# Sample attention scores: one fp32 product a position replaced by two one-pass products of split keys

## The chip, the cores and the metric

One core of one Trainium2 chip runs the whole program. The metric is the device time of one execution in microseconds (us). Engines: TensorE (PE; PEld is its weight load), VectorE (DVE), ScalarE (ACT), GpSimd (POOL), and SyncE (SP), which issues most transfers.

## The reference, cut to what matters

The model is one step of a 2-layer hybrid decoder, for a prompt of 1024 tokens and for 8 samples with 4096 past tokens each. The change lies in the sample's sparse attention (4 heads of 64), where the past's keys come from paged cache rows. Per sample:

```python
part_a = jnp.einsum('bnjcd,cjde->bnce', rows, cmp_w[:, :CMP_STRIDE])      # 16 past tokens -> one compressed row
part_b = jnp.einsum('bnjcd,cjde->bnce', rows, cmp_w[:, CMP_STRIDE:])
kv_cmp = part_a[:, :-1] + part_b[:, 1:] + pe_term
s_c = einsum('bqhd,bnd->bhqn', qb, kv_cmp[:, :, 0]) * scale + bias         # compressed scores
imp = jnp.einsum('bhqn,nj->bqj', _masked_softmax(s_c, ...), overlap)       # importance of the 64-token blocks
top_s, top_i = lax.top_k(score, topk)                                      # 16 blocks
s_s = einsum('bqhd,bqkjd->bhqkj', qb, sel[..., 0, :]) * scale + bias       # scores of the chosen blocks
o = g0 * o_c + g1 * softmax(s_s) @ v_s + g2 * o_w                          # o_w: window of 512
```

All of it is float32, and the choice of blocks depends on the scores.

## The kernel before, in words

The stage is the function nsa_sample, run once a layer (twice in all). A sample's 4096 past rows are two halves (T = 0, 1) of 128 partitions by 16 positions j, each row with compressed key, compressed value, selected key, selected value. GpSimd loads a half with an indirect DMA (`load`), and copies its two keys into a staging tile of [128, 16, 128] (`stage`, L3066); from the third sample on each iteration is stage, stage, load, load, and a load waits for the values of an earlier sample (semaphore s_pv).

For each sample bb there are four groups n = 4 bb + jg of four positions (QTR = 4):

- keys(n) on PE: eight 128x128 transposes, one PSUM bank for each half (banks 2 (n%2) + T); keys(n) on ACT: two copies of 128x512 into kT (ring of 4; semaphore kT).
- scores(n) on PE (L3109): four fp32 matmuls with 72 stationary columns of wall (8 with the key's compression weights folded into the query, for both parts of a compressed row; the rest hold the query of 4 heads shifted by position), 256 moving columns, summed over 16 positions in bank 4 + bb%2.

When a sample's four groups are done: score_rows (ACT) copies the rows to SBUF, turn_scores (PE) transposes them back, and DVE reads them in take (L3376, L3378; semaphore s_read). Then the chain of the sample c_ = bb - 1 runs while PE scores sample bb. PE's order in group jg of sample bb:

- each group: keys(n+1), scores(n).
- jg 0: turn_scores ahead of scores, cmp_rows after (waits for s_read and for the preceding sample's result).
- jg 2: importance (waits for DVE's imp) ahead of scores; turn_choice (sel), half of cmp_values (L3148), spread after.
- jg 3: turn_max ahead of scores; send_max (L3164), the other half of cmp_values, values (L3169), turn_values (L3177) after.

DVE's order for a sample: take, weights of two samples on (L3369, L3370; fills wall), cmp_softmax (L3383 to L3391; c_max goes to ACT for the exponential, c_exp comes back), choose (L3395 to L3403; top 16), mask (L3412, L3413), shift (L3417 to L3420), out, value_cols. Most DVE operations go through `link`, which waits for the operation just issued to be done before the next.

In sample 0 PE runs the window attention (`window(i)`) between the score groups in place of a chain; after sample 7 the chain runs alone. The setup (query, weights) is in the same tile as kT; it is done before the first keys.

Every engine runs its instructions in the order written; a wait stops what is behind it.

Of the kernel before, what the change touches and what calls it, by code (L numbers as in the profile page):

```python
# [15 lines left out]
F32 = mybir.dt.float32  # L16
# [2926 lines left out]
def nsa_sample(kit, env, io, l, ahead):  # L2943
# [5 lines left out]
    s0 = PADROWS + SEQ  # L2949
    MS = 72  # L2950
    QTR = 4
    with ExitStack() as c:
        def sb(name, shape, dt=F32):
# [3 lines left out]
        idx = sb("e_idx", [P, 2 * NB], I32)  # L2957
        kT = sb("e_kT", [P, 4, 4, 2, P])
        w2 = sb("e_w2", [P, 16, HD])
        wq = sb("e_wq", [HD, NB, 16, 2 * H])  # L2960
        wall = sb("e_wall", [P, 2, 16 * MS + MS])
        qbd = sb("e_qbd", [P, NB, 2, H])
# [5 lines left out]
        ng = sb("e_ng", [H, NB, 3])  # L2968
        srow = sb("e_srow", [MS, 256])
        ss = sb("e_ss", [P, NB, NSLOT, H])  # L2970
        sw = sb("e_sw", [P, NB, WSLOT, H])
        sc = sb("e_sc", [P, 2, 2, H])
        scm = sb("e_scm", [H, 256])
        pcp = sb("e_pcp", [H, 257])
# [12 lines left out]
        yb = sb("e_yb", [H, NB, HD])  # L2987
        y = sb("e_y", [H, NB, HD])
        AHEAD = 2

# [8 lines left out]
        wT = last[:, 2048:3072].rearrange("p (a n) -> p a n", a=16)  # L2999
        flat_kT = kT[:].rearrange("p a j t n -> p (a j t n)")  # L3000
        wk = flat_kT[0:HD, 0:2048].rearrange("p (q n) -> p q n", q=32)
        qq = flat_kT[0:NB, 2048:2560].rearrange("p (h r d) -> p h r d", h=H, r=2)
        prod = flat_kT[0:HD, 2048:3072].rearrange("p (r b j h) -> p r b j h", r=2, b=NB, j=16)
        zq = flat_kT[0:NB, 3072:3724]
        per = flat_kT[0:32, 3724:3852]
        pev_in = flat_kT[0:16, 3852:3980]
        wst = stg[:, 1].rearrange("p t j n -> p (t j n)")[:, 0:NB * 256].rearrange("p (b n) -> p b n", b=NB)
# [7 lines left out]
        with nc.Block() as b:  # L3015
# [275 lines left out]
            def _(act):  # L3291
                def keys(n):
                    for T in range(2):
                        act.wait_ge(S("k_turned"), 2 * n + T + 1)
                        if n >= 4 and T == 0:
                            act.wait_ge(S("k_used"), n - 3)
                        A.activation(kT[:, n % 4, :, T, :], ps[:, 2 * (n % 2) + T, :].rearrange("p (j n) -> p j n", j=4),
                                     ACT.Copy).then_inc(S("kT"), 1)
# [62 lines left out]
            def _(dve):  # L3361
                link = Link(dve, S("v"))

                def weights(bb):

                    if bb >= 2:
                        dve.wait_ge(S("k_used"), QTR * (bb - 1))
                    w3 = wall[:, bb % 2]
                    link(V.tensor_copy(w3[0:HD, 0:16 * MS].rearrange("p (j c) -> p j c", c=MS)[:, :, 0:2 * H], wq[:, bb]))  # L3369
                    link(V.tensor_copy(w3[HD:P, 8:8 + 16 * (MS + H)].rearrange("p (j c) -> p j c", c=MS + H)[:, :, 0:H],  # L3370
                                       qbd[HD:P, bb, 1, :].unsqueeze(1).to_broadcast([HD, 16, H])), S("wall"))

                def take(bb):
                    dve.wait_ge(S("s_turned"), bb + 1)
                    t3 = ps[:, 4 + bb % 2, 0:2 * MS].rearrange("p (t c) -> p t c", t=2)
                    link(V.tensor_tensor(ss[:, bb, 0:32, :].rearrange("p (t j) h -> p t (j h)", t=2), t3[:, :, 2 * H:MS],  # L3376
                                         tabs.slc[:].rearrange("p (t j) h -> p t (j h)", t=2), ALU.add))
                    link(V.tensor_tensor(sc[:].rearrange("p r t h -> p t r h"), t3[:, :, 0:2 * H].rearrange("p t (r h) -> p t r h", r=2),  # L3378
                                         qpe[:, bb].unsqueeze(1).to_broadcast([P, 2, 2, H]), ALU.add), S("s_read"))

                def cmp_softmax(bb):
# [4 lines left out]
                    link(V.memset(cand[:], 1.0e30))  # L3386
                    dve.wait_ge(S("c_exp"), bb + 1)
                    link(V.reciprocal(st[0:H, 3:4], st[0:H, 2:3]))
# [48 lines left out]
                def window(i):  # L3437
# [12 lines left out]
                    if i == 3:  # L3450
# [14 lines left out]
                                     0.125, None, ALU.mult), S("qq"))  # L3465
                link(V.memset(wall[:], 0.0))
                dve.wait_ge(S("q_turned"), 1)
# [154 lines left out]
```

## Time and profile before

| | us |
|---|---|
| median of 3 runs | 4122.63 (4120.8 to 4123.36) |
| profiled execution, first to last instruction (its own time) | 4111.3 |
| what the median has over that span | 11.3 |
| PE busy, DVE busy, ACT busy, POOL busy in it | 3677.8, 1908.6, 1260.1, 411.4 |
| first to last reading of scores (L3376), layer 0, layer 1 | 146.97, 145.50 |

The busy times are of the whole program, in which this stage is a small part; the stage's own are in the rows below. A busy PE isn't PE at its peak: matmuls overlap, and their ends are modelled.

### The profile page before, as it was taken

How to read it: one execution, taken by the hardware profiler on the slowest of the kernel's cores; microseconds unless marked ns; L12 is line 12 of the kernel's file. 1: busy time of each engine (PE TensorE's matmuls, PEld its weight loads, DVE VectorE, ACT ScalarE, POOL GpSimd, SP SyncE). 2: the span in 40 equal slices, each digit the busy share in tenths (PEclk: the TensorE clock that was granted, in tenths of full speed). 3: DMA queues.
4: the chain of work that ended last, by engine and by line, in shares of the span. 5: the costliest groups of instructions: out<-in, count | busy, mean ns of one | idle time of the engine just before them, and what ended most of it. 6: DMA issues, size and time to landing. Idle time of an engine off the chain costs nothing. (4 is left out here: it accounts for less than half of the span.)

```text
span 4111.3 us, 55178 instructions
## 1 busy us (share of the span) xinstructions
PE 3677.8 (89%) x22004; PEld 3151.8 (77%) x22004; DVE 1908.6 (46%) x3752; ACT 1260.1 (31%) x2863; POOL 411.4 (10%) x287
## 2 busy tenths in 40 slices
PE   5999697698979999999979996967798999999998
PEld 3888587446668999997768885854465799999875
DVE  3234487663444333335541336875533543333345
ACT  2111265452222212124331113645422321121333
POOL 0035101002100000000000550010021100000000
PEclk9999799798989999999989997978898999999999
DMA  7344332306332222255542433332252422222653
GB/s 241 130 145 148 100 110 83 103 7 221 161 123 90 65 75 64 76 189 192 199 156 92 165 129 110 99 96 58 90 213 94 152 64 78 62 78 62 231 180 134
DMA packets 304475, 499.98 MB, mean 122 GB/s; under 512 B 66757, under 2 KB 228325, under 8 KB 299632
## 3 DMA queue, kind: packets, MB, share of 16 engines
q1 hardware_dynamic: 298955, 421.21, 32.1%
q0 software_dynamic: 4608, 67.11, 4.0%
q10 hardware_dynamic: 656, 8.13, 0.6%
q8 instruction: 175, 2.87, 0.3%
q14 instruction: 81, 0.66, 0.1%
HBM read 395.16 MB, written 116.52 MB: 124 GB/s over the span
## 5 line engine op out<-in xcount | busy, mean ns | idle before, releaser
L1042 PE MATMUL ps<-h_hi,fu_hi 128*128 128x344 f32 x2112 | 682.3, 323 | 10.1 <-DVE h_lo L1266 7.3
L1044 PE MATMUL ps<-h_hi,fu_lo 128*128 128x344 f32 x2112 | 677.5, 321 | 0.0
L1043 PE MATMUL ps<-h_lo,fu_hi 128*128 128x344 f32 x2112 | 677.1, 321 | 0.0
L565 PE MATMUL ps<-zi_whi,h_hi 128*128 128x468 f32 (+1 forms) x1152 | 433.4, 376 | 49.6 <-DVE zi_wlo L646 49.6
L1042 PEld LDWEIGHTS ps<-h_hi,fu_hi 128*128 128x128 f32 x2112 | 398.1, 188 | 14.1 <-DVE h_lo L1266 7.8
L1044 PEld LDWEIGHTS ps<-h_hi,fu_lo 128*128 128x128 f32 x2112 | 398.8, 189 | 0.0
L1043 PEld LDWEIGHTS ps<-h_lo,fu_hi 128*128 128x128 f32 x2112 | 398.2, 189 | 0.0
L569 PE MATMUL ps<-zi_wlo,h_hi 128*128 128x468 f32 (+1 forms) x1024 | 384.5, 375 | 0.0
L570 PE MATMUL ps<-zi_whi,h_lo 128*128 128x468 f32 (+1 forms) x1024 | 384.1, 375 | 0.0
L1068 PE MATMUL ps<-fd_whi,fd_fhi 128*128 128x512 f32 x704 | 276.6, 393 | 15.0 <-DVE fd_flo L1283 14.2
L565 PEld LDWEIGHTS ps<-zi_whi,h_hi 128*128 128x128 f32 x1152 | 217.6, 189 | 79.2 <-DVE h_lo L642 50.8
L1070 PE MATMUL ps<-fd_whi,fd_flo 128*128 128x512 f32 x704 | 275.3, 391 | 0.0
L1069 PE MATMUL ps<-fd_wlo,fd_fhi 128*128 128x512 f32 x704 | 274.6, 390 | 0.0
L570 PEld LDWEIGHTS ps<-zi_whi,h_lo 128*128 128x128 f32 x1024 | 193.4, 189 | 25.4
L569 PEld LDWEIGHTS ps<-zi_wlo,h_hi 128*128 128x128 f32 x1024 | 193.6, 189 | 24.7
L1277 DVE TENSOR_TENSOR fd_wlo<-w_ahead,fd_whi 128x1024 fp32r<-128x1024 f32 x88 | 107.7, 1224 | 176.8 <-ACT fd_whi L1131 176.8
L1356 DVE TENSOR_TENSOR fu_f<-fu_c,ps 128x344 f32<-128x344 f32 x132 | 67.2, 512 | 239.6 <-PE ps L1044 187.2
L608 ACT ACTIVATE zi_z<-ps 128x468 f32<-128x468 f32 (+1 forms) x64 | 35.7, 559 | 450.6 <-PE ps L570 450.6
L646 DVE TENSOR_TENSOR zi_wlo<-zi_raw,zi_whi 128x468 fp32r<-128x468 f32 (+1 forms) x128 | 96.9, 764 | 165.0 <-ACT zi_whi L600 163.9
L1344 DVE TENSOR_SCALAR fu_c<-fu_g,fu_side 128x1024 f32<-128x1024 f32 x44 | 33.1, 753 | 301.2 <-ACT fu_g L1176 301.1
L1068 PEld LDWEIGHTS ps<-fd_whi,fd_fhi 128*128 128x128 f32 x704 | 132.6, 188 | 51.0 <-DVE fd_wlo L1277 18.6
L580 POOL TENSOR_TENSOR zi_h<-zi_h,zi_cw 128x768 f32<-128x768 f32 x64 | 123.0, 1922 | 464.6 <-DMA zi_h<-z 460.9
(624 smaller groups left out, 6736.4 us busy)
## 6 DMA issues: line engine op xcount, KB each, us to landing
w_ahead<-w_ffn_down SPq DMA_DIRECT2D x44, 1024.0 KB, 5.5
z<-zi_z SPq DMA_DIRECT2D x112, 234.0 KB
zi_h<-z SPq DMA_DIRECT2D x64, 384.0 KB, 4.6
f_all<-fu_f SPq DMA_DIRECT2D x44, 516.0 KB, 3.3
w_ahead<-w_ffn_gate SPq DMA_DIRECT2D x44, 512.0 KB, 4.8
w_ahead<-w_ffn_up SPq DMA_DIRECT2D x44, 512.0 KB, 6.1
fd_raw<-w_ffn_down SPq DMA_DIRECT2D x22, 1024.0 KB, 5.7
zi_raw<-w_in SPq DMA_DIRECT2D x24, 936.0 KB, 5.5
```

Source lines behind the costliest of these rows:

```text
L565: nc.tensor.matmul(out, rows_hi, w_hi[:, i % 2, k, c0], start=(k == 0), stop=False)
L569: nc.tensor.matmul(out, rows_hi, w_lo[:, i % 2, k, c0], start=False, stop=False)
L570: m = nc.tensor.matmul(out, rows_lo, w_hi[:, i % 2, k, c0], start=False, stop=(k == KD - 1))
L580: link(G_.tensor_tensor(zs[:, k], zs[:, k], cw[:, k, :], ALU.mult))
L646: V.tensor_tensor(w_lo[:, i % 2, k, 0:span(i)], raw[:, part(i, k), 0:span(i)], w_hi[:, i % 2, k, 0:span(i)].bitcast(F32), ALU.subtract).th ...
L1042: nc.tensor.matmul(out, up_hi[f % 2][:, j, k, :], h_hi[:, k, seg], start=(k == 0), stop=False)
L1043: nc.tensor.matmul(out, up_hi[f % 2][:, j, k, :], h_lo[:, k, seg], start=False, stop=False)
L1044: m = nc.tensor.matmul(out, up_lo[f % 2][:, j, k, :], h_hi[:, k, seg], start=False, stop=(k == KD - 1))
L1068: nc.tensor.matmul(out, hi, w_hi[:, q, part], start=(f == 0), stop=False)
L1069: nc.tensor.matmul(out, hi, w_lo[:, q, part], start=False, stop=False)
L1070: m = nc.tensor.matmul(out, lo, w_hi[:, q, part], start=False, stop=(f == NF - 1))
L1277: V.tensor_tensor(w_lo[:, q], raw(pp)[:, f % 2], w_hi[:, q].bitcast(F32), ALU.subtract).then_inc(S("w_low"), 1)
```

## The change

Each position's fp32 product becomes two products in the one-pass format fp32r that add up in the same PSUM region. The keys are split: ACT's copy rounds them to fp32r (kT_hi), and DVE subtracts it from the PSUM original (keys_low, kT_lo, also fp32r). The stationary columns are 80: 40 of the rounded query weights and 40 of what the rounding left (MS = 40, twice), so that one product with kT_hi and one with kT_lo give all four combinations. Since a region of 40 columns holds the shifted queries of 8 positions, not 16, scores of positions 0 to 7 and 8 to 15 go to two halves of a bank.

What follows from it: score_rows copies 80x512 instead of 72x256, turn_scores has four transposes instead of two, take has four operations instead of two (high and low columns are added), weights six instead of two (copy and subtract). PE's key transposes and scores wait for kT_low instead of kT; the key ring has 2 places instead of 4, so ACT's copy of group n waits for the scores of n - 2. keys_low(n) is placed in DVE's order by hand: after take, after cmp_max (the first part of cmp_softmax, now a function of its own), after cmp_softmax, after mask. The setup data and the two key tiles lie over each other at a fixed place.

```diff
-    MS = 72
+    MS = 40
+    KR = 2
...
-        kT = sb("e_kT", [P, 4, 4, 2, P])
-        wall = sb("e_wall", [P, 2, 16 * MS + MS])
+        wall = sb("e_wall", [P, 2, 32 * MS + 2 * MS], F32R)
-        srow = sb("e_srow", [MS, 256])
+        srow = sb("e_srow", [2 * MS, 512])
+        csum = sb("e_csum", [P, 2, 2 * H])
...
+        kT_hi = k_at("e_kTh", [P, KR, 4, 2, P], F32R)
+        kT_lo = k_at("e_kTl", [P, KR, 4, 2, P], F32R)
+        setup = set_at("e_set", [P, 4096])
...
                     if n >= 2:
-                        pe.wait_ge(S("kT"), 2 * (n - 1))
+                        pe.wait_ge(S("kT_low"), 2 * (n - 1))
...
-                    pe.wait_ge(S("kT"), 2 * n + 2)
+                    pe.wait_ge(S("kT_low"), 2 * n + 2)
...
-                        m = nc.tensor.matmul(ps[0:MS, 4 + bb % 2, 0:256], wall[:, bb % 2, MS * j:MS * j + MS],
-                                             kT[:, n % 4, i].rearrange("p t n -> p (t n)"), start=(j == 0), stop=(j == 15))
+                        out, both = ps[0:2 * MS, 4 + bb % 2, 256 * (j // 8):256 * (j // 8) + 256], wall[:, bb % 2, 2 * MS * j:2 * MS * j + 2 * MS]
+                        nc.tensor.matmul(out, both, kT_hi[:, n % KR, i].rearrange("p t n -> p (t n)"), start=(j % 8 == 0), stop=False)
+                        m = nc.tensor.matmul(out, both, kT_lo[:, n % KR, i].rearrange("p t n -> p (t n)"), start=False, stop=(j % 8 == 7))
...
                     for T in range(2):
-                        m = nc.tensor.transpose(ps[:, 4 + bb % 2, T * MS:T * MS + MS], srow[:, T * P:T * P + P], ident[0:MS, 0:MS])
+                        for q in range(2):
+                            a = (2 * T + q) * 2 * MS
+                            m = nc.tensor.transpose(ps[:, 4 + bb % 2, a:a + 2 * MS], srow[:, q * 256 + T * P:q * 256 + T * P + P], ident[0:2 * MS, 0:2 * MS])
...
-                        if n >= 4 and T == 0:
-                            act.wait_ge(S("k_used"), n - 3)
+                        if n >= KR and T == 0:
+                            act.wait_ge(S("k_used"), n - KR + 1)
...
-                    A.activation(srow[:], ps[0:MS, 4 + bb % 2, 0:256], ACT.Copy).then_inc(S("s_rows"), 1)
+                    A.activation(srow[:], ps[0:2 * MS, 4 + bb % 2, :], ACT.Copy).then_inc(S("s_rows"), 1)
...
+                    c3 = w3[0:HD, 0:32 * MS].rearrange("p (j c) -> p j c", c=2 * MS)
+                    link(V.tensor_copy(c3[:, :, 0:2 * H], wq[:, bb]))
+                    link(V.tensor_tensor(c3[:, :, MS:MS + 2 * H], wq[:, bb], c3[:, :, 0:2 * H].bitcast(F32), ALU.subtract))
+                    own = qbd[HD:P, bb, 1, :].unsqueeze(1).to_broadcast([HD, 8, H])
+                    for q in range(2):
...
+                        link(V.tensor_copy(hi, own))
+                        link(V.tensor_tensor(lo, own, hi.bitcast(F32), ALU.subtract), S("wall") if q else None)
+
+                def keys_low(n):
+                    for T in range(2):
+                        dve.wait_ge(S("kT_high"), 2 * n + T + 1)
+                        V.tensor_tensor(kT_lo[:, n % KR, :, T, :], ps[:, 2 * (n % 2) + T, :].rearrange("p (j n) -> p j n", j=4),
+                                        kT_hi[:, n % KR, :, T, :].bitcast(F32), ALU.subtract).then_inc(S("kT_low"), 1)
...
+                    link(V.tensor_tensor(to, t4[:, :, 0::2, 2 * H:MS], tabs.slc[:].rearrange("p (t q i) h -> p t q (i h)", t=2, q=2), ALU.add))
+                    link(V.tensor_tensor(to, to, t4[:, :, 1::2, 2 * H:MS], ALU.add))
+                    link(V.tensor_reduce(csum[:], t4[:, :, :, 0:2 * H].rearrange("p t w n -> p t n w"), AX.X, ALU.add))
+                    link(V.tensor_tensor(sc[:].rearrange("p r t h -> p t r h"), csum[:].rearrange("p t (r h) -> p t r h", r=2),
                                          qpe[:, bb].unsqueeze(1).to_broadcast([P, 2, 2, H]), ALU.add), S("s_read"))
...
-                for i in range(4):
-                    window(i)
+                keys_low(0)
+                for n in range(1, QTR + 1):
+                    window(n - 1)
+                    keys_low(n)
                 for bb in range(NB):
+                    n = QTR * (bb + 1) + 1
                     take(bb)
+                    if n < QTR * NB:
+                        keys_low(n)
                     if bb + 2 < NB:
                         weights(bb + 2)
+                    cmp_max(bb)
+                    if n < QTR * NB:
+                        keys_low(n + 1)
                     cmp_softmax(bb)
+                    if n < QTR * NB:
+                        keys_low(n + 2)
                     choose(bb)
                     mask(bb)
+                    if n + 3 < QTR * NB:
+                        keys_low(n + 3)
                     shift(bb)
```

## Rows read from the trace of the kernel before

**Rows 1.** Stretches: length, busy us of PE, PEld, DVE, ACT, POOL, then granted clock.
```profile
984.72:1131.69 146.97, 138.59 (x1125) 96.91 (x1123) 65.43 (x229) 40.72 (x88) 29.47 (x21) 1.00 0.44 171
3007.80:3153.30 145.50, 138.58 (x1125) 96.91 (x1123) 64.61 (x229) 40.70 (x88) 29.46 (x21) 1.00 0.44 173
1026.08:1047.29 21.21, 20.07 (x165) 14.12 (x164) 10.18 (x34) 6.12 (x14) 5.71 (x5) 1.00 0.50 199
```

**Rows 2.** Timeline of one sample, layer 0: start us, us, engine, line, operation, idle before.
```profile
1040.40 0.38 PE L3164 MATMUL ps<-e_dg,t_ones 4*128 4x4 f32 x2
...
1045.57 0.46 PE L3177 MATMUL ps<-ident,e_us 64*128 64x64 f32 x4
...
1047.29 0.29 DVE L3376 TENSOR_TENSOR e_ss<-ps,t_slc 128x128 f32<-128x128 f32 x1 [0.45 <-PE ps L3116]
...
1047.82 2.17 DVE L3369 COPY e_wall<-e_wq 64x128 f32<-64x128 f32 x1
...
1048.01 1.90 POOL L3066 COPY e_stg<-e_pages 128x2048 f32<-128x2048 f32 x1
...
1051.14 0.41 DVE L3385 TENSOR_REDUCE e_st<-e_scm 4x1 f32<-4x256 f32 x1
...
1052.29 0.15 DVE L3388 RECIPROCAL e_st<-e_st 4x1 f32<-4x1 f32 x1 [0.55 <-ACT e_scm L3308]
...
1053.29 0.26 DVE L3391 TENSOR_TENSOR e_imp<-e_imp,e_pcp 4x63 f32<-4x63 f32 x1
...
1054.32 0.21 DVE L3395 COPY e_cand<-ps 4x62 f32<-4x62 f32 x1 [0.77 <-PE ps L3133]
...
1055.11 1.89 POOL L3066 COPY e_stg<-e_pages 128x2048 f32<-128x2048 f32 x1 [5.20 <-DMA e_pages<-cache_nsa_kv,e_idx]
...
1055.89 1.15 DVE L3401 TENSOR_SCALAR e_cand<-e_cand 4x65 f32<-4x65 f32 x1
...
1059.55 0.29 DVE L3412 TENSOR_TENSOR e_ss<-e_ss,ps 128x128 f32<-128x128 f32 x1 [2.00 <-PE ps L3155]
...
1060.07 1.09 ACT L3297 ACTIVATE e_kT<-ps 128x512 f32<-128x512 f32 x2 [6.57 <-PE ps L3097]
...
1060.44 1.89 PE L3109 MATMUL ps<-e_kT,e_wall 128*72 128x256 f32 x8
...
1061.03 0.22 DVE L3418 TENSOR_SCALAR e_dg<-ident,e_st 4x4 f32<-4x4 f32 x1
```

**Rows 3.** DVE groups by shape: busy us, mean ns of one, idle before.
```profile
L2198 DVE TENSOR_TENSOR r_NLT<-ps,r_w 128x512 f32<-128x512 f32 x16 | 11.1, 691 | 2.4 <-ACT r_w L1895 2.0
L3427 DVE TENSOR_TENSOR e_uT<-ps,e_pev 128x32 f32<-128x32 f32 x32 | 6.1, 191 | 1.2 <-DVE e_y L3435 0.2
```

**Rows 4.** Timeline of two matmuls of the gate and up projection.
```profile
1300.03 0.32 PE L1042 MATMUL ps<-h_hi,fu_hi 128*128 128x344 f32 x1
1300.19 0.32 PE L1043 MATMUL ps<-h_lo,fu_hi 128*128 128x344 f32 x1
```

**Rows 5.** Timelines around two GpSimd copies, layer 0 and layer 1.
```profile
1089.84 1.89 POOL L3066 COPY e_stg<-e_pages 128x2048 f32<-128x2048 f32 x1
1090.69 0.17 DVE L3378 TENSOR_TENSOR e_sc<-ps,e_qpe 128x16 f32<-128x16 f32 x1
...
2972.90 0.68 DVE L3478 TENSOR_TENSOR e_kT<-e_kT 64x512 f32<-64x512 f32 x1
2972.96 2.38 POOL L3066 COPY e_stg<-e_pages 128x2048 f32<-128x2048 f32 x1
```

**Rows 6.** The stretches table, two microseconds of the last sample's tail, layer 0.
```profile
1134.00:1135.00 1.00, 0.00 (x0) 0.00 (x0) 0.38 (x3) 0.60 (x2) 0.00 (x0) 0.51 0.00 0
1140.00:1141.00 1.00, 1.00 (x2) 0.00 (x0) 0.00 (x0) 0.00 (x0) 0.00 (x0) 0.57 0.00 0
```

**Rows 7.** Timeline of the same tail, TensorE.
```profile
1136.30 0.37 PE L3129 MATMUL ps<-e_imp,t_ones 4*4 4x64 f32 x2 [3.46 <-DVE e_imp L3391]
1137.76 3.42 PE L3148 MATMUL ps<-e_pages,e_pcT 128*32 128x512 f32 x4 [0.58 <-DVE e_pcT L3396]
```

More of the change, by code:

```diff
@@ L2988, in nsa_sample @@
         y = sb("e_y", [H, NB, HD])
+        k_at, set_at = Place(nc, nc.sbuf_base, l), Place(nc, nc.sbuf_base, l)
+        kT_hi = k_at("e_kTh", [P, KR, 4, 2, P], F32R)
+        kT_lo = k_at("e_kTl", [P, KR, 4, 2, P], F32R)
+        setup = set_at("e_set", [P, 4096])
         AHEAD = 2
@@ L2999, in nsa_sample @@
         wT = last[:, 2048:3072].rearrange("p (a n) -> p a n", a=16)
[L3000 to L3006, printed above, removed]
+        wk = setup[0:HD, 0:2048].rearrange("p (q n) -> p q n", q=32)
+        qq = setup[0:NB, 2048:2560].rearrange("p (h r d) -> p h r d", h=H, r=2)
+        prod = setup[0:HD, 2048:3072].rearrange("p (r b j h) -> p r b j h", r=2, b=NB, j=16)
+        zq = setup[0:NB, 3072:3724]
+        per = setup[0:32, 3724:3852]
+        pev_in = setup[0:16, 3852:3980]
         wst = stg[:, 1].rearrange("p t j n -> p (t j n)")[:, 0:NB * 256].rearrange("p (b n) -> p b n", b=NB)
@@ L3294, in keys @@
                         act.wait_ge(S("k_turned"), 2 * n + T + 1)
-                        if n >= 4 and T == 0:
-                            act.wait_ge(S("k_used"), n - 3)
-                        A.activation(kT[:, n % 4, :, T, :], ps[:, 2 * (n % 2) + T, :].rearrange("p (j n) -> p j n", j=4),
-                                     ACT.Copy).then_inc(S("kT"), 1)
+                        if n >= KR and T == 0:
+                            act.wait_ge(S("k_used"), n - KR + 1)
+                        A.activation(kT_hi[:, n % KR, :, T, :], ps[:, 2 * (n % 2) + T, :].rearrange("p (j n) -> p j n", j=4),
+                                     ACT.Copy).then_inc(S("kT_high"), 1)
                 def score_rows(bb):
@@ L3368, in weights @@
                     w3 = wall[:, bb % 2]
-                    link(V.tensor_copy(w3[0:HD, 0:16 * MS].rearrange("p (j c) -> p j c", c=MS)[:, :, 0:2 * H], wq[:, bb]))
-                    link(V.tensor_copy(w3[HD:P, 8:8 + 16 * (MS + H)].rearrange("p (j c) -> p j c", c=MS + H)[:, :, 0:H],
-                                       qbd[HD:P, bb, 1, :].unsqueeze(1).to_broadcast([HD, 16, H])), S("wall"))
+                    c3 = w3[0:HD, 0:32 * MS].rearrange("p (j c) -> p j c", c=2 * MS)
+                    link(V.tensor_copy(c3[:, :, 0:2 * H], wq[:, bb]))
@@ new lines, in weights @@
+                    link(V.tensor_tensor(c3[:, :, MS:MS + 2 * H], wq[:, bb], c3[:, :, 0:2 * H].bitcast(F32), ALU.subtract))
+                    own = qbd[HD:P, bb, 1, :].unsqueeze(1).to_broadcast([HD, 8, H])
+                    for q in range(2):
+                        a = 16 * MS * q + 2 * H
+                        hi = w3[HD:P, a:a + 8 * (2 * MS + H)].rearrange("p (j c) -> p j c", c=2 * MS + H)[:, :, 0:H]
+                        lo = w3[HD:P, a + MS:a + MS + 8 * (2 * MS + H)].rearrange("p (j c) -> p j c", c=2 * MS + H)[:, :, 0:H]
+                        link(V.tensor_copy(hi, own))
+                        link(V.tensor_tensor(lo, own, hi.bitcast(F32), ALU.subtract), S("wall") if q else None)
@@ L3373, in take @@
+                def keys_low(n):
[3 more added lines that the diff above has]
+                                        kT_hi[:, n % KR, :, T, :].bitcast(F32), ALU.subtract).then_inc(S("kT_low"), 1)
                 def take(bb):
                     dve.wait_ge(S("s_turned"), bb + 1)
-                    t3 = ps[:, 4 + bb % 2, 0:2 * MS].rearrange("p (t c) -> p t c", t=2)
@@ L3376, in take @@
-                    link(V.tensor_tensor(ss[:, bb, 0:32, :].rearrange("p (t j) h -> p t (j h)", t=2), t3[:, :, 2 * H:MS],
-                                         tabs.slc[:].rearrange("p (t j) h -> p t (j h)", t=2), ALU.add))
-                    link(V.tensor_tensor(sc[:].rearrange("p r t h -> p t r h"), t3[:, :, 0:2 * H].rearrange("p t (r h) -> p t r h", r=2),
+                    t4 = ps[:, 4 + bb % 2, 0:8 * MS].rearrange("p (t w c) -> p t w c", t=2, w=4)
+                    to = ss[:, bb, 0:32, :].rearrange("p (t q i) h -> p t q (i h)", t=2, q=2)
@@ L3379, in take, with cmp_max @@
+                    link(V.tensor_tensor(to, t4[:, :, 0::2, 2 * H:MS], tabs.slc[:].rearrange("p (t q i) h -> p t q (i h)", t=2, q=2), ALU.add))
+                    link(V.tensor_tensor(to, to, t4[:, :, 1::2, 2 * H:MS], ALU.add))
+                    link(V.tensor_reduce(csum[:], t4[:, :, :, 0:2 * H].rearrange("p t w n -> p t n w"), AX.X, ALU.add))
+                    link(V.tensor_tensor(sc[:].rearrange("p r t h -> p t r h"), csum[:].rearrange("p t (r h) -> p t r h", r=2),
                                          qpe[:, bb].unsqueeze(1).to_broadcast([P, 2, 2, H]), ALU.add), S("s_read"))
-                def cmp_softmax(bb):
+                def cmp_max(bb):
@@ L3386, in cmp_softmax @@
                     link(V.memset(cand[:], 1.0e30))
+                def cmp_softmax(bb):
                     dve.wait_ge(S("c_exp"), bb + 1)
@@ L3465, in _ @@
                                      0.125, None, ALU.mult), S("qq"))
-                link(V.memset(wall[:], 0.0))
+                link(V.memset(wall[:].bitcast(F32), 0.0))
                 dve.wait_ge(S("q_turned"), 1)
```

## The prediction

> **What bounds the kernel now.** I read the stretches table first, because the share of an engine over the whole span says nothing about one stage. From the first to the last reading of scores (L3376, sample 0 to sample 7) the stage takes 146.97 us in layer 0 and 145.50 us in layer 1, seven periods of about 20.9 us each [rows 1]. In each row the columns are the length, the busy times of PE, weight loads, DVE, ACT and POOL, and the granted clock. PE is busy 138.6 us of it and DVE 65: it looks like a stage bound by TensorE, with half of DVE free. The timeline of one sample comes second, and corrects that [rows 2]. Many short waits run through it, in which one engine hands to the next: take (L3376), weights (L3369, L3370), the compressed softmax (L3383 to L3391), the top-16 choice (L3395 to L3401), the mask (L3412, L3413), the shift (L3417, L3418), the values. PE fills their gaps with key transposes and score products. So the length of a period is that of this chain wherever PE has no backlog, and DVE carries most of it. I measure from the start of turn_values (V, 1045.57). In this sample importance's input is ready at V+7.98 (1053.55, end of L3391), the choice at V+11.47 (L3401, held up), the shift at V+15.68 (1061.25), and the next V comes 5.17 after send_max (1040.40 to 1045.57). Third, groups by shape for prices, and last the granted clock where PE idles.
>
> **The change part by part.** Times are sums from those rows. A linked DVE operation is followed by about 0.035 us of gap (L3385 ends at 1051.55, and so on).
>
> *Score products.* Before: four positions are eight records in 1.89 us, starts 0.216 apart ((1.89 - 0.38)/7, with 0.38 for one) [rows 2]. The one-pass form of this width isn't in the trace; 344 columns start 0.16 apart [rows 4]. Bounds for 256 columns: 0.12 by columns, 0.16 if the start distance doesn't shrink. I take 0.12, the nearest by what both rows share (time per column). Eight of them: 0.92 instead of 1.73, 0.81 saved for each of 64 groups, 52 us of PE time in both layers. It counts only where PE ends last.
>
> *keys_low.* Two subtractions 128x512 from PSUM a group, on DVE. The nearest row of that shape and source is 691 ns [rows 3]; bounds: the same with no gap 1.38, with two gaps 1.45; I take 1.42. Four a sample: 5.7 us of DVE. The question is which of them lie in a wait.
>
> *take.* From two operations (0.49) to four: two of the size of L3376 (0.29), a reduction of 64 elements (between L3427's 0.19 and L3376's 0.29; 0.25 taken), and a small addition of 0.17 (L3378) [rows 5]. With gaps 1.14, starting 0.14 later for two more turning transposes (between 0 and 0.2).
>
> *weights.* From two to six operations, 0.22 (unhindered L3369, estimated from L3427 and L3376, 0.19 to 0.29), 0.29, and twice about 0.35: 1.42 with gaps.
>
> *The port.* L3369 takes 2.17 in this sample, and it ends at 1049.99, when the GpSimd copy that began at 1048.01 has just ended (1049.91) [rows 2]. An addition with one input from PSUM isn't held: L3378 takes 0.17 inside such a copy. An addition with both inputs in SBUF and a copy do exclude each other: the copy at 2972.96 takes 2.38, not 1.89, behind L3478 [rows 5]. The new last addition of take has both inputs in SBUF (csum, qpe). It would start at V+2.78, and the copy runs V+2.44 to 4.34. So I let it end at V+4.44: in four of seven samples (1 to 4; in the others the copy lies earlier or there is none) s_read comes 1.5 late. Bounds: 0 and 1.6. The wait behind it is real: PE's cmp_rows, then keys and scores are queued behind s_read. The Trainium skill's page "SBUF — State Buffer", section "SBUF: two separate sides", has it that such a pair locks each other out for the whole instruction, whichever comes first. Rows here show only the copy waiting for an addition; by them alone the addition might slip through, and the sum would be 4 x 1.5 x 2 = 12 us smaller.
>
> **The walk of one sample**, times after V, durations as above:
> - take 1.86 to 4.44 (held); keys_low 4.48 to 5.90 (its copy by ACT is long done); weights 5.90 to 7.33; the copy is over, so what held L3369 is gone.
> - cmp_max: three operations of 0.41 [rows 2] and the memset, to 8.8. keys_low lies over the exponential (c_exp would be in at 9.4, wait 0.55 before): 8.83 to 10.25, 0.85 beyond it.
> - softmax 1.26 (1052.29 to 1053.55); the second GpSimd copy (1055.11, V+9.54, here) falls on its two-input operations and holds them by 0 to 0.7, 0.1 taken: importance's input at about 11.6, not 7.98.
> - keys_low 11.63 to 13.05, over a wait of 0.77 (L3395). choose, without the copy that made L3401 1.15: 1.75, to 14.84.
> - choice to mask 2.51 (1057.04 to 1059.55), mask 0.73: 18.1. PE's key transposes come with it; ACT's two copies lie 3.03 to 4.12 after the choice (1060.07, 1.09 long), so keys_low, whose second half waits for them, can end only at 19.9 (18.96 and one subtraction of 0.69, plus 0.2 of the first half's overhang), then shift 0.53 (L3418's 0.22, and a reduction estimated at 0.3 like L3376): 20.47. PE's scores, 0.81 shorter there, are done by 19.3 and no longer matter.
> - next V: 20.47 + 0.05 + 5.17 = 25.7, not 21.2 to 21.9.
>
> Where the copy doesn't hold take (samples 0, 5, 6), all of it moves up by 1.5: 24.1, and 24.3 or 24.6 with a little of a copy left. A layer: 4 x 25.7 + 24.6 + 24.3 + 24.1 = 175.8, against 147.0 and 145.5: +28.8 and +30.3. The first sample, whose products stand before the window's values, gains (0 to 3.2, four groups by 0.81; I take 2.3, since the first low parts wait for ACT). The last sample's tail adds 0.6 (take), the larger memset 0.2. So +56 us in both layers.
>
> *The clock.* In the walk PE has the score group freed at 5.90 and one set of key transposes left, together under 2 us, and then is idle from about 7.7 to 11.6, 3.9 us, in each period. In the old tail PE waits 3.46 us for L3391; the granted clock is 0.51, the lower of its two levels (1.2 GHz), within that wait, and still low when the four products of L3148 come, which take 3.42 [rows 6, 7]; half of that, 1.7, is what the clock costs there, and in the loop four such products with all that stands around them fit into the 2.51 between choice and mask. In the loop the clock was 1.00 throughout [rows 1]. Bounds a period: 0 (no fall), 1.7 (those products), 3.0 (also what else lies in the 3.03 from the choice to ACT's key copies, 1.3 doubled). I take 2.0, nearest to the products alone, 14 times: +28. The Trainium skill's "TensorE: Matmul & The Clock Gate", section "HAM oscillation — how this bites in real kernels", tells of kernels whose short bursts start at the lower clock every time; by it all 14 periods pay, and without a fall the sum would stay at +56.
>
> SBUF tiles and the setup's place change no wait: the setup data were overlaid on the key tile before too. The shorter key ring (2, not 4) makes ACT wait for scores two groups back, done well before in the walk. ACT's score row is longer (at most 0.6 instead of 0.37), under the values.
>
> **Sum.** 56 + 28 = 84 on the profiled execution's own span of 4111.3. The runs' median, 4122.63, lies 11.3 above the span; I add the sum to the median: 4207.
>
> **Rivals.**
> 1. *DVE as above, the clock holds*: 4179. For: in the loop the clock has stood at 1.00 through all its short waits [rows 1]. Against: the wait forecast is longer than the tail's 3.46.
> 2. *PE is the bound after all, and DVE's work lies in DVE's waits*: 52 us saved less 2 for the extra turning, 4073. For: PE 20.07 of 21.21 busy and DVE 11 us idle a sample, more than the 7.3 us added (5.7, 0.65, 1.0). It holds if keys_low ends before PE reaches each score group and before the link of the chain that follows it; it decides as soon as less than about 3 of the added 7.3 lies on the chain. Against: the order written into DVE's queue puts each keys_low right ahead of a chain step, with waits of 0.45 to 0.77 to cover 1.42, while the long waits (2.00 before L3412, most of the 5.17 under the values) are left empty.
> 3. *Half of it hides*: the low parts and weights are cheaper or better covered than I walk them, the two effects nearly cancel: 4123 to 4155.
> 4. *The low clock stays on through the values and the next group*: 4 us more a period than the 2.0, 4250 and above.
>
> **How the numbers follow.** Forecast .5, rival 1 .24, rival 2 .10, rival 3 .10, rival 4 .06. Range: from 4135, the middle of rival 3, to 4245, short of rival 4; this leaves out about 2 in 10 and takes in the bounds of port and clock. A change under 0.2%, 8 us, can't be told from none in this kernel. Faster .10 (rival 2); the same .04 (low end of rival 3); slower .86.
>
> **What would show it.** Starts of take (L3376's successor) about 24 to 28 us apart; DVE busy near 15 to 17 a sample with almost no gap from take to importance; the last addition of take 1.5 us long in samples 1 to 4; PE idle about 3.9 us ahead of importance, waiting for DVE; a granted clock under 1.00 in the loop. It is wrong if takes lie under 21 apart, if PE's waits ahead of importance stay near 1 us, or if one-pass products of 256 columns start 0.2 or more apart.

## The result and the profile after

The changed kernel takes 4199.02 us (median of 4 runs, 4196.26 to 4203.02), the kernel before in the same setting 4122.99 (4120.8 to 4128.51): ratio 1.018, 95% interval 1.0165 to 1.0194. The medians lie 76.0 apart. The profiled execution spans 4194.4 us, 83.1 more than before's; these are single executions, and the one of before was fast (its span lies 11.3 under its median, the changed kernel's 4.6).

The stretches table of the changed kernel, with the columns of [rows 1]: first to last reading of scores (now L3397) in each layer, sample 2 of layer 0, and four single microseconds of that sample.

```profile
991.08:1176.09 185.01, 140.95 (x1139) 102.15 (x1137) 105.63 (x322) 41.73 (x88) 30.16 (x21) 0.85 0.35 137
3052.45:3239.82 187.37, 142.14 (x1139) 103.43 (x1137) 106.71 (x322) 41.61 (x88) 30.15 (x21) 0.85 0.35 135
1044.68:1072.03 27.35, 20.31 (x168) 14.72 (x166) 16.19 (x47) 6.19 (x14) 5.69 (x5) 0.88 0.39 154
1054.00:1055.00 1.00, 0.39 (x5) 0.28 (x5) 0.93 (x3) 0.00 (x0) 0.00 (x0) 0.98 0.88 377
1055.00:1056.00 1.00, 1.00 (x8) 0.98 (x8) 1.00 (x3) 0.00 (x0) 0.00 (x0) 0.50 0.23 98
1061.00:1062.00 1.00, 1.00 (x5) 0.68 (x5) 0.00 (x0) 0.00 (x0) 0.00 (x0) 0.61 0.00 0
1062.00:1063.00 1.00, 1.00 (x10) 0.83 (x10) 0.68 (x2) 0.48 (x1) 0.00 (x0) 1.00 0.00 0
```

The seven periods grew by 38.0 us in layer 0 and 41.9 in layer 1: 79.9 of the 83.1. PE is busy as long as before although it has less to do, since the granted clock is 0.85, not 1.00; DVE went from 65 to 106 us. The lower level (0.50, 1.2 GHz) begins just behind importance's start at 1054.61 and ends just ahead of 1062.

The timeline of that sample, which answers to [rows 2, 5, 7]: start, us, engine, line, operation, idle before.

```profile
1044.68 0.29 DVE L3397 TENSOR_TENSOR e_ss<-ps,t_slc 128x128 f32<-128x128 f32 x1 [0.60 <-PE ps L3123]
1045.25 1.90 POOL L3070 COPY e_stg<-e_pages 128x2048 f32<-128x2048 f32 x1
1045.59 1.60 DVE L3400 TENSOR_TENSOR e_sc<-e_csum,e_qpe 128x16 f32<-128x16 f32 x1
1047.22 1.29 DVE L3390 TENSOR_TENSOR e_kTl<-ps,e_kTh 128x512 fp32r<-128x512 f32 x2
...
1048.42 0.21 DVE L3377 CAST e_wall<-e_wq 64x128 fp32r<-64x128 f32 x1
...
1048.86 0.28 PE L3114 MATMUL ps<-e_kTh,e_wall 128*80 128x256 f32 x1
1048.97 0.28 PE L3115 MATMUL ps<-e_kTl,e_wall 128*80 128x256 f32 x1
...
1051.79 1.90 POOL L3070 COPY e_stg<-w_ahead 128x2048 f32<-128x2048 f32 x1 [4.64 <-DMA w_ahead<-cache_nsa_kv,e_idx]
...
1052.76 1.07 DVE L3413 TENSOR_SCALAR e_pcp<-e_scm,e_st 4x256 f32<-4x256 f32 x1
...
1054.30 0.26 DVE L3415 TENSOR_TENSOR e_imp<-e_imp,e_pcp 4x63 f32<-4x63 f32 x1
...
1054.61 0.27 PE L3136 MATMUL ps<-e_imp,t_ones 4*4 4x64 f32 x2 [4.01 <-DVE e_imp L3415]
...
1057.75 3.62 PE L3155 MATMUL ps<-e_pages,e_pcT 128*32 128x512 f32 x4
...
1062.00 0.29 DVE L3436 TENSOR_TENSOR e_ss<-e_ss,ps 128x128 f32<-128x128 f32 x1 [3.92 <-PE ps L3162]
...
1064.72 0.22 DVE L3442 TENSOR_SCALAR e_dg<-ident,e_st 4x4 f32<-4x4 f32 x1
```

What to see: take's last addition ends at 1047.19, just behind the first copy (1047.15). A keys_low and six operations of weights follow without a gap. The second copy holds L3413 (1.07; unhindered it takes 0.34), as it does in samples 0 to 4 of both layers (0.41 to 2.07). PE waits 4.01 for importance; then the four products of L3155 take 3.62 instead of the 1.9 that they take in the loop before, and mask waits 3.92 instead of 2.00 [rows 2]. Score products start 0.11 to 0.12 apart at full clock. The shorter key ring cost nothing: every wait of ACT ahead of its key copies (L3304) that the trace shows ends with the key transposes (L3101), none with scores.

In the table of groups for the whole program (busy us, mean ns, idle before) the 128 subtractions cost what [rows 3] gave:

```profile
L3390 DVE TENSOR_TENSOR e_kTl<-ps,e_kTh 128x512 fp32r<-128x512 f32 x128 | 82.7, 686 | 15.7 <-ACT e_kTh L3304 13.6 <-DVE e_cand L3408 0.3
```

### The profile page after: what moved, and what is told of

It is laid out like the page before. It is cut to its first block and busy times, and to the rows that moved or that the text cites. A ratio compares the mean times of both kernels' runs of the same rounds, so it can differ in the third digit from the quotient of the medians.

```text
span 4194.4 us, 55470 instructions
## 1 busy us (share of the span) xinstructions
PE 3684.8 (88%) x22036; PEld 3165.8 (75%) x22036; DVE 2017.8 (48%) x3976; ACT 1263.3 (30%) x2863; POOL 411.2 (10%) x287
## 5 line engine op out<-in xcount | busy, mean ns | idle before, releaser
L570 PEld LDWEIGHTS ps<-zi_whi,h_lo 128*128 128x128 f32 x1024 | 193.2, 189 | 25.3
```

The lines of the kernel that those rows point to most:

```text
L570: m = nc.tensor.matmul(out, rows_lo, w_hi[:, i % 2, k, c0], start=False, stop=(k == KD - 1))
```

## The experiments

The kernel before was timed again beside the experiments (medians 4123.8 to 4125.9, single runs 4112 to 4137). Since whole times spread by some 10 us to either side, I read each kernel by its time and by the length of its seven periods, first to last take, in one profiled execution. "Changed" stands for the changed kernel: 185.01 and 187.37 there, 4199.02; before: 146.97 and 145.50.

**1. DVE's queue in another order (e_order).**

```diff
 take(bb)
-keys_low(n)
-weights(bb + 2)
 cmp_max(bb)
-keys_low(n + 1)
+keys_low(n)
 cmp_softmax(bb)
-keys_low(n + 2)
+keys_low(n + 1)
 choose(bb)
+keys_low(n + 2)
 mask(bb)
-keys_low(n + 3)
 shift(bb)
+keys_low(n + 3)
+weights(bb + 2)
```

> The changed kernel with DVE's queue in another order and nothing else: each keys_low is moved behind the chain link whose wait it is to cover (the first over the wait for the exponential, the second over the wait for importance's products, the third over the wait between choice and mask, the fourth behind shift, under the values), and weights behind the fourth, under the values too. Theory (the place of DVE's work on the chain costs the time, not its amount): two of four keys_low still add 0.5 to 0.8 us each, weights and the other two add nothing, PE has a score group and a set of key transposes left to do ahead of importance, so that its wait there falls from 4.0 to under 2 us and the clock stays up. Period about 22.2 us in samples 1 to 4 and 20.7 in the others, instead of 23.4 to 27.4; about -35 us a layer, 4120 to 4140 us in all. Rival A (DVE's total is what counts, wherever it stands): at most 15 us back, 4184 or more. Rival B (PE's saved 52 us show once the order is right): below 4110.

Measured: 4146.08 us, ratio to before 1.0051 (1.0034 to 1.0068). The stretches, with a sample that has copies and one that hasn't:

```profile
995.91:1151.77 155.86, 127.35 (x1139) 98.92 (x1137) 107.17 (x321) 42.11 (x88) 30.15 (x21) 0.95 0.41 162
3026.25:3185.72 159.47, 131.66 (x1139) 100.98 (x1137) 107.35 (x321) 42.22 (x88) 30.19 (x21) 0.91 0.41 159
1039.98:1063.44 23.46, 18.88 (x168) 14.82 (x167) 15.63 (x47) 6.32 (x14) 5.69 (x5) 0.93 0.45 180
1111.14:1131.86 20.72, 17.38 (x168) 13.58 (x167) 14.41 (x48) 6.22 (x14) 3.13 (x2) 1.00 0.48 194
```

DVE works as long as in the changed kernel (107 us a layer), yet 29.2 and 27.9 us are back, 57 of the 79.9. The place of the work was most of its price, a part of it by way of the clock (0.95 and 0.91 for 0.85); both rivals have fallen. It missed the forecast of 4120 to 4140 by 6: in samples 1 to 4 the hold in take stayed, PE then waited again behind it for its score group (2.10 us ahead of L3114), and the clock fell at that place instead, as TensorE's timeline of the sample that begins at 1039.98 shows:

```profile
1042.54 0.60 PE L3131 MATMUL ps<-ident,e_sc 128*4 128x128 f32 x4 [1.72 <-DVE e_sc L3400]
1042.97 1.04 PE L3101 MATMUL ps<-ident,e_stg 128*128 128x128 f32 x8
1046.10 0.34 PE L3114 MATMUL ps<-e_kTh,e_wall 128*80 128x256 f32 x1 [2.10 <-DVE e_kTl L3390]
...
1047.36 0.41 PE L3115 MATMUL ps<-e_kTl,e_wall 128*80 128x256 f32 x1
1047.58 1.91 PE L3101 MATMUL ps<-ident,e_stg 128*128 128x128 f32 x8
1049.41 0.37 PE L3136 MATMUL ps<-e_imp,t_ones 4*4 4x64 f32 x2
```

Eight key transposes take 1.04 us ahead of that wait and 1.91 behind it; importance, whose input was ready at 1047.2, runs at 1049.41.

**2. Work for PE that serves nothing (e_filler).**

```diff
 if jg == 2:
+    if c_: pe.wait_ge(S("uT"), c_)
+    for _ in range(12 if c_ == NB - 2 else 24):
+        nc.tensor.transpose(ps[:, 7, 0:P], ident[:], ident[:])
     importance(c_)
```

> The changed kernel with work for PE that serves nothing: 24 transposes of the identity (12 in sample 6) into a free PSUM bank ahead of importance, about 3.1 us in a wait of 3.3 to 5.0 (1.5 in one of 1.8). Theory (the wait ahead of importance lets the clock fall, and the four cmp_values products behind it pay): the granted clock stays at 1.00 through the loop, the four products take 1.9 us instead of 3.62, the wait ahead of mask falls from 3.9 to about 2.0, 1.7 to 2.0 us a period 14 times: 4170 to 4176. Rival A (those products are long for another cause than the wait ahead of importance): 3.62 as before, 4195 to 4203. Rival B (the filler comes late and holds importance up): 4205 or more.

Measured: 4180.89 us, ratio 1.0133 (1.0105 to 1.0161). The stretches, the last two a sample with copies and sample 6 of layer 1:

```profile
987.49:1163.21 175.72, 142.98 (x1295) 110.77 (x1293) 105.67 (x321) 41.59 (x88) 30.14 (x21) 0.96 0.37 144
3043.82:3220.22 176.40, 144.23 (x1295) 112.47 (x1293) 105.27 (x321) 41.82 (x88) 30.14 (x21) 0.95 0.36 143
3095.34:3120.66 25.32, 20.03 (x192) 16.17 (x190) 16.09 (x48) 6.20 (x14) 5.69 (x5) 1.00 0.42 166
3200.06:3220.22 20.16, 16.76 (x161) 12.84 (x158) 11.59 (x39) 4.32 (x10) 0.00 (x0) 1.00 0.00 1
```

The four products behind importance, in a sample where the clock fell and in one where it stayed:

```profile
1078.22 3.44 PE L3155 MATMUL ps<-e_pages,e_pcT 128*32 128x512 f32 x4
...
3108.30 1.90 PE L3155 MATMUL ps<-e_pages,e_pcT 128*32 128x512 f32 x4
```

More work for PE makes the stage 20.3 us shorter: the clock's part is shown. Where it stayed at 1.00 (6 periods of 14) the products take 1.90 again and the gain is about the forecast 2.0 in samples with copies (2.0 to 2.3; 25.32 for 27.30 in the one shown) and more without (20.16 for 24.54 in sample 6). In the other eight it fell all the same (0.94 in seven of them, 0.87 in one), in the one that begins at 1065.77 within a wait of 1.28 ahead of the choice (L3146). The sample at 3095.34 has the same wait of 1.28 at the same place and stays at 1.00. So the wait ahead of importance isn't the only thing that lets it fall, 20 of an expected 24 to 28 us came back, and the time lies 5 above the theory's 4170 to 4176. Rival A and rival B have fallen.

**3. The two-input addition ahead of the copy (e_first).**

```diff
+link(V.tensor_reduce(csum, t4 ...)); link(V.tensor_tensor(sc, csum, qpe ...), S("s_comp"))
 link(V.tensor_tensor(to, t4 ..., tabs.slc ...)); link(V.tensor_tensor(to, to, t4 ...), S("s_read"))
-link(V.tensor_reduce(csum, t4 ...)); link(V.tensor_tensor(sc, csum, qpe ...), S("s_read"))
```

> The changed kernel with the four operations of take in another order: the reduction and the addition of two SBUF inputs first, with a signal of their own for PE, the two additions to the selected scores behind them. The GpSimd copy begins 0.57 us after take's start; the addition would now begin 0.26 after it. Theory (the copy holds an addition of two SBUF inputs that comes while it runs): the addition takes 0.17 us instead of 1.60 in samples 1 to 4 of both layers, and what follows it comes 1.4 earlier: 8 times 1.4, 11 us back, 4188. Rival A (the lock-out only moves on to the next operation that reads SBUF, weights or the softmax): 4195 to 4199. Rival B (the 1.60 has nothing to do with the copy, it belongs to this operation when it follows the reduction): the addition still takes 1.6, 4199.

Measured: 4203.52 us, ratio 1.0193 (1.0167 to 1.0219); periods 185.37 and 185.58, no gain. The timeline of one sample:

```profile
1039.80 0.93 POOL L3058 DMA_INDIRECT e_pages<-cache_nsa_kv,e_idx  x1 [0.30 <-issue]
...
1040.44 2.24 DVE L3398 TENSOR_TENSOR e_sc<-e_csum,e_qpe 128x16 f32<-128x16 f32 x1
...
1040.73 1.91 POOL L3070 COPY e_stg<-e_pages 128x2048 f32<-128x2048 f32 x1
```

None of the three expectations: the addition begins 0.29 us ahead of the copy and still ends with it (1042.68, the copy 1042.64), so it is held the longer, in samples 1 to 4 of both layers (2.24 to 2.25). GpSimd's page request was running when it began; unhindered (0.17) it would have been done 0.12 ahead of the copy.

**4. Without the low part of the keys (e_no_low).**

```diff
-matmul(out, both, kT_hi ..., stop=False); m = matmul(out, both, kT_lo ..., start=False, ...)
+m = matmul(out, both, kT_hi ..., stop=(j % 8 == 7))
 def keys_low(n):
-    (two subtractions)
+    pass
```

> The changed kernel without the low part of the keys: the two subtractions a group on DVE and the second of the two products a position are left out, so that scores lack what the low part adds; PE waits for ACT's copies alone. Theory (keys_low stands on the chain four times a sample): 1.3, 0.85, 0.65 and about 1.2 us come back, 4.0 a period or 56 us in all, and 28 more if the clock stays up then: 4115 to 4145. Rival A (the longer take and weights and the copy that holds take carry most of it): 20 us back, 4179. Rival B (PE is the bound and its work is what counts; another 0.46 us for each of 64 groups gone, 30 us): 4169 with DVE's periods unchanged.

Measured: 4148.86 us, ratio 1.0055 (1.0032 to 1.0077). The stretches:

```profile
984.91:1144.61 159.70, 121.72 (x1027) 84.84 (x1024) 71.76 (x268) 41.57 (x88) 30.50 (x21) 0.87 0.41 159
3022.50:3185.33 162.83, 123.21 (x1027) 85.72 (x1025) 74.59 (x268) 41.52 (x88) 30.48 (x21) 0.86 0.40 156
```

Timeline of one sample's softmax in it:

```profile
1061.72 1.89 POOL L3070 COPY e_stg<-e_pages 128x2048 f32<-128x2048 f32 x1 [4.16 <-DMA e_pages<-cache_nsa_kv,e_idx]
...
1062.11 1.61 DVE L3411 TENSOR_TENSOR e_imp<-e_imp,e_pcp 4x63 f32<-4x63 f32 x1
1063.78 0.27 PE L3135 MATMUL ps<-e_imp,t_ones 4*4 4x64 f32 x2 [3.31 <-DVE e_imp L3411]
```

Taking keys_low away from the changed kernel is worth 25.3 and 24.5 us a layer, 3.6 a period: near the theory's 4.0, without the clock's 28, so that the time lies 4 above its 4115 to 4145; both rivals' times have fallen. With score groups of 0.7 us on PE (before 1.89) the stage is still 12.7 and 17.3 us longer than before: PE isn't the bound. The clock fell in all 14 periods, whose waits ahead of importance are 1.2 to 3.6 us. In the sample shown, as in three more, the softmax comes early enough for the second copy to hold its last addition (1.61, where the changed kernel has 0.26).

**5. take without its last addition (e_sum).**

```diff
-link(V.tensor_reduce(csum, t4 ...)); link(V.tensor_tensor(sc, csum, qpe ...), S("s_read"))
+link(V.tensor_reduce(csum, t4 ...), S("s_read"))      # cmp_rows turns csum
```

> The changed kernel with take's last addition left out: the reduction's result goes to PE as it is. What is left out is a constant for each head, the same in all its compressed scores, which the softmax takes away again. take then has no operation with two SBUF inputs. Theory A (the hold in take is all that the path loses there): take ends 1.6 us earlier in samples 1 to 4 and 0.2 in the others, all of it arrives at importance: 14 us back, 4188 beside 4202 for the changed kernel in this setting. Theory B (the second GpSimd copy takes the place of the first: the softmax comes earlier, and its last addition, two SBUF inputs, waits for that copy's end, as it did in two of the samples of the kernel without the low parts, where it took 1.61): at most 0.6 a sample, 4194 to 4200, with the last addition of the softmax at 1 us or more.

Measured: 4181.27 us, ratio 1.0142 (1.0122 to 1.0163). The stretches:

```profile
985.05:1164.53 179.48, 140.25 (x1139) 102.69 (x1137) 102.40 (x314) 41.63 (x88) 30.22 (x21) 0.84 0.36 141
3035.46:3211.10 175.64, 135.36 (x1139) 99.33 (x1137) 102.13 (x315) 41.62 (x88) 30.21 (x21) 0.87 0.37 144
```

17.3 us of periods are back, somewhat more than theory A's 14, and B's time has fallen. B's mechanism is there too: the softmax's last addition took 1.39 to 1.56 in six of the 14 samples, beside 0.26. How much of the gain that takes back isn't shown, since the stretch at the lower clock lies at another place in these samples.

**6. The subtractions alone, on the kernel before (b_low).** Its diff is that of the change for keys_low, its places and PE's waits, with a scratch tile as output.

> The kernel before with one part of the change alone: the subtractions that make the low part of the keys (into a scratch tile that nobody reads), at the places in DVE's queue and with the waits of PE that they have in the changed kernel. Products stay in plain fp32, take and weights as they were. Theory (the place on the chain is the price): the first hides in part behind the GpSimd copy that holds weights anyway, the others add 0.75, 0.65 and 1.2, so 2.7 a period in samples 1 to 4 and up to 4.0 in the others, 45 us in both layers: 4170. PE still has its longer products to do, and the clock stays up. Rival A (the clock falls here too): 28 more, 4195. Rival B (DVE's work lies in DVE's waits, PE is the bound): 4124 to 4130.

Measured: 4148.36 us, ratio 1.0058 (1.0042 to 1.0075). The stretches, the last one sample 1 of layer 0:

```profile
994.88:1149.30 154.42, 140.61 (x1125) 97.20 (x1123) 90.35 (x283) 40.81 (x89) 29.58 (x21) 0.99 0.41 162
3037.76:3192.09 154.33, 140.49 (x1125) 97.19 (x1123) 90.70 (x284) 40.83 (x89) 29.54 (x21) 0.99 0.41 163
1016.47:1038.80 22.33, 20.14 (x165) 14.11 (x164) 13.46 (x41) 6.12 (x14) 5.70 (x5) 1.00 0.48 189
```

TensorE's timeline at importance in that sample:

```profile
1023.47 0.27 PE L3130 MATMUL ps<-e_imp,t_ones 4*4 4x64 f32 x2 [1.46 <-DVE e_imp L3400]
```

+7.5 and +8.8 us, 1.1 to 1.3 a period, where 2.7 to 4.0 were expected; 25 to 26 us of DVE work a layer are hidden to two thirds. The other 8 us by which the medians differ (24.6) aren't in the seven periods of these executions; where they lie isn't shown. The clock stayed at 1.00 in 12 of 14 periods; PE waits 1.45 to 1.67 ahead of importance in samples 1 to 4 of both layers, and in two of these eight it fell. Both rivals fell, and so did the theory's price.

**7. weights alone moved, on the kernel before (b_weights).** The call of weights stands behind shift there.

> The kernel before with weights moved from behind take to behind shift, under the values, and nothing else. It tells how much of what the reordered kernels win belongs to weights alone. Theory (weights, held by the GpSimd copy to 2.17 us, stands on the chain): the compressed softmax comes 1.9 us earlier in samples 1 to 4 and 0.5 in the others, until PE is the bound with 20.1 us of work: 1.0 a period, 4108 to 4114. Rival (PE's queue or the second copy gives it back): 4120 to 4126.

Measured: 4123.55 us, ratio 0.9995 (0.9984 to 1.0006); 144.30 and 144.18 us of periods, 4.0 less in the two layers together: 0.3 a period where 1.0 was expected, and the rival's time. Importance's input comes 0.8 us earlier in samples 1 to 4, not 1.9 (5.46 for 6.26 behind the start of take), and PE no longer waits for it. PE is busy 138.6 of a layer's 144.2: there it is nearly the bound, and a shorter chain buys little. In samples 1, 2 and 4 the second copy holds the last operation of choose (0.86 to 1.24 instead of 0.18), as the rival has it, and PE waits for the choice.

**8. Order, split and take without its addition (e_best), and the same without the split (e_order_sum).**

```diff
 take(bb)                      # as in 5
+keys_low(n, first half)
 cmp_max(bb)
-keys_low(n)                   # the rest as in 1
+keys_low(n, second half)
```

> The changed kernel with DVE's queue in the other order, the first keys_low of a sample split (one half over PE's turning of the compressed scores, the other over the exponential), and take without its last addition (a constant per head, which the softmax takes away again). Theory (with no hold in take, PE's wait ahead of the compressed scores' turning is short, PE has its score group ready earlier, and the clock stays up as it did in samples 0 and 5 of the reordered kernel, whose periods were 20.5): 20.0 to 20.8 a period, 140 to 145 us a layer from the first take to the last, 4105 to 4122. Rival A (the second GpSimd copy holds the softmax and the clock falls in samples 1 to 4, as in the reordered kernel with 23.5): 4135 to 4146.

> The reordered kernel with take's last addition left out (a constant per head that the softmax takes away), and the first keys_low of a sample whole again, behind the maximum of the compressed scores: the best kernel so far without its split. It tells which of the two edits took the reordered kernel from 23.5 to about 20.2 us a period in samples 1 to 4. Theory (the hold in take starts it: with it gone PE's wait ahead of its score group stays near 2 us, but no second wait stands ahead of it, so the clock stays up in most periods): 20.6 to 21.2 a period, 143 to 148 us a layer, 4114 to 4124. Rival (the wait of 2.1 us ahead of the score group, which only the split shortens to 1.4, is what lets the clock fall): clock 0.93 in samples 1 to 4 and 22.2 to 23 a period, 4130 to 4140.

Measured: e_best 4113.98 us, ratio to before 0.9974 (0.9961 to 0.9986); e_order_sum 4122.08, 0.9993 (0.9978 to 1.0008). The stretches of each:

```profile
990.61:1133.81 143.20, 121.59 (x1139) 93.35 (x1137) 99.68 (x315) 41.58 (x88) 30.14 (x21) 0.99 0.45 177
3010.40:3151.54 141.14, 119.96 (x1139) 93.14 (x1137) 98.54 (x315) 41.59 (x88) 30.16 (x21) 1.00 0.46 179
1032.43:1052.73 20.30, 17.37 (x168) 13.59 (x167) 14.74 (x47) 6.20 (x14) 5.69 (x5) 1.00 0.53 208
```

```profile
983.33:1129.12 145.79, 123.06 (x1139) 94.89 (x1137) 96.26 (x314) 41.78 (x88) 30.16 (x21) 0.98 0.44 174
2997.58:3143.22 145.64, 122.86 (x1139) 94.60 (x1137) 96.20 (x315) 41.79 (x88) 30.14 (x21) 0.98 0.44 174
```

Both lie in the range of their theories. With the hold gone most samples run at full clock (13 of 14, and 11 of 14 without the split), mostly at 20 to 21 us. The kernel with the split is 2.6 and 4.5 us a layer shorter in these executions; that the split does it isn't shown, as the intervals of the two ratios overlap. e_best is faster than both kernels: with all of the change's DVE work (less one addition) the stage is 8.1 us shorter than before. PE is busy 17.37 of 20.30, so what is left is the chain again, not PE; and at 0.99 of the clock it is busy 121.6 us a layer, not the 141 of the changed kernel.

## Why the prediction was right, and where it missed

Milestones of one sample with copies, us after the start of take (b_low: sample 1; changed: sample 2). Sample 3 of before [rows 2], from which the prediction was walked, is the longest of its layer, as its second copy holds L3401 for 1.15; sample 2 [the last of rows 1] stands beside it:

```profile
1032.09 0.26 DVE L3391 TENSOR_TENSOR e_imp<-e_imp,e_pcp 4x63 f32<-4x63 f32 x1
...
1037.69 0.29 DVE L3412 TENSOR_TENSOR e_ss<-e_ss,ps 128x128 f32<-128x128 f32 x1 [2.00 <-PE ps L3155]
...
1039.17 0.22 DVE L3418 TENSOR_SCALAR e_dg<-ident,e_st 4x4 f32<-4x4 f32 x1
```

| | before, 3 | before, 2 | b_low | changed |
|---|---|---|---|---|
| importance's input ready | 6.26 | 6.27 | 6.94 | 9.88 |
| mask begins | 12.26 | 11.61 | 12.45 | 17.32 |
| second operation of shift done | 13.96 | 13.31 | 15.39 | 20.26 |
| next take | 21.86 | 21.21 | 22.33 | 27.35 |

From b_low to the changed kernel are 5.02: take ends 2.01 later (two operations more, and the hold), weights add 0.20, the second copy's hold of L3413 0.73, the lower clock between choice and mask 1.93, the rest 0.15.

*The walk.* Forecast 25.7 and 2.0 for the clock, 27.7 a period with copies; measured 26.9 to 27.4 in samples 1 to 4. Importance's input was put at V+11.6; with V at 1042.81 it is 11.75. Two errors cancel in that: the pair of subtractions overlaps, so the next operation starts 1.20 after it, not 1.42, and the second copy's hold is 0.73 here, not 0.1 (0.62 to 1.07 in samples 1 to 3 of layer 0; in sample 0, where I had no copy at that place, it makes L3413 2.07).

*The port.* Forecast: the addition ends with the copy, 1.5 late, in samples 1 to 4. The operation takes 1.59 to 1.60 there, and 0.17 unhindered. The rule of the Trainium skill, "SBUF — State Buffer", section "SBUF: two separate sides", by which the one of such a pair that starts first locks the other out, agrees with L3400, which began behind the copy's start. By the order of the copy and the addition alone it doesn't fit e_first, where the addition began 0.29 us ahead of the copy and was held all the same; there the page request came first. e_sum shows that the hold had a price on the path.

*The products.* 0.12 was right (eight at 0.12 are 0.96, not the 0.92 of the sum; it moves nothing here). That the saving counts only where PE ends last was right too: in e_no_low PE has still less to do and the stage is longer than before.

*The clock.* Size right in the samples with copies: 1.93 in the walk, 1.98 between the 25.32 and 27.30 of e_filler. In samples 5 and 6 it was too small: 2.9 to 4.4 between the changed kernel and e_filler where that stayed at 1.00. The reason was too narrow: I tied it to a wait of 3.9 us. In sample 6 it fell after 1.83, in e_no_low's sample 6 with no wait over 1.3; in b_low, with before's longer products, it fell in only two of eight periods with waits of 1.45 to 1.67. The Trainium skill's "TensorE: Matmul & The Clock Gate", section "HAM oscillation — how this bites in real kernels", has a kernel whose short bursts start at the lower clock every time; the changed kernel agrees in that the clock fell in all of its 14 periods. What else in a period decides it stays open.

*What missed in the sum.* Sample 6: forecast at 24.1 and 2.0 for the clock, measured 23.35 and 24.54. No fourth keys_low and no weights are left to issue there (its DVE row has 40 operations, not 47), which the walk forgot: at full clock it takes 20.16, and the larger price of the clock hid part of that. The first sample's gain of 2.3 a layer isn't found: from GpSimd's first instruction of the stage to the first take are 51.2 us (before 51.2) in layer 0 and 47.1 (53.3) in layer 1, and the same stretch is 47.5 to 52.1 in e_best and b_low, so this term is smaller than what moves it. The seven periods were forecast 87.1 us longer in both layers and are 79.9. All the rest was forecast at about -3 and came out at +3.2, from larger pieces of both signs (+6.3 lie ahead of the first stage, where the program is the same). So that the whole comes out at 83.1 beside 84 is in part chance; the medians lie 76.0 apart.

*What the kernel was bound by.* "A chain carried by DVE, not PE" was too simple for before. b_low and b_weights show both near the end: the subtractions alone cost 1.1 to 1.3 a period, as two of the four are covered. By the table (b_low against sample 2 of before) the first adds nothing, since weights ends 2.93 us behind the start of take in both, held by the copy; the second adds 0.67, the third 0.17, the fourth 1.24, of which 0.96 is gone again by the next take. And a chain made shorter gains 0.3 a period before PE ends last. With the products that they serve they cost 3.6 a period in the changed kernel, where those covers are gone: the hold moved from weights (L3377 takes 0.21) to take, ahead of keys_low, and PE, whose score groups are shorter, waits 0.94 us for send_max (L3171; 0.22 in b_low). So what a part costs alone on before was a third of what it costs here.

*The rivals.* That PE is the bound after all fell with e_no_low (half as many one-pass products, still slower than before). That the clock holds, and that half hides, fell with the trace. That the lower level stays on through the values fell for samples 0 to 5: in the sample shown it is 1.00 again from 1062. In sample 6 it came, without that rival's price: there the lower level lasts until 1171.01 and 3236.07, into the values that begin at 1170.62 and 3233.16.

## What to carry to other kernels

When a change takes work from the busy engine and gives some to an idle one, look where in the idle one's queue it stands: with DVE's work in one order the two stages are 79.9 us longer than before, in another 22.9, and in that order with one pair of subtractions split and one held addition less 8.1 shorter. Price added work together with what else changes: what hides it (another engine's work, a stall that is paid anyway) can be removed by the same change. And work taken from TensorE is no gain where it only waits longer for the next link, and the clock can fall there, as it did here.

## What the runs showed of the hardware that was not expected

- An addition of two SBUF inputs that begins 0.29 us ahead of the GpSimd copy, during GpSimd's page request, is held for 2.24 us (samples 1 to 4 of both layers). In the kernel before, L3369 began 0.19 us ahead of its copy, in a request too, and was held to the copy's end [rows 2]. The multiplication of two 4x1 SBUF inputs at 1070.53, inside the request that began at 1070.39, took 0.15. When in a request the hold begins isn't settled.
- A multiplication of 4x256 by a scalar (L3413, SBUF in and out) is held by the copy too, 2.07 beside 0.34, though it starts 0.04 us ahead of it (997.73, 997.77); in e_no_low the reduction from SBUF that runs from 1061.67, as the copy of 1061.72 begins, took 0.41, as without a copy.
- 2.8 us of useless transposes a period (1.5 in sample 6) made the two stages 20.3 us faster together.
